# Clearing the semaphores of closed programs on five engines instead of one

## The edit

The loop over the semaphores in the closing block is cut into five, each with a stride of five through the list. GpSimd, SyncE, TensorE, ScalarE and VectorE each clear their fifth within the same block. The number of clears, of blocks and of barriers stays as it is.

```diff
             with self.nc.Block() as block:
                 @block.gpsimd
                 def _(pool):
-                    for s in self.sems:
+                    for s in self.sems[0::5]:
                         pool.sem_clear(s)
+
+                @block.sync
+                def _(sp):
+                    for s in self.sems[1::5]:
+                        sp.sem_clear(s)
+
+                @block.tensor
+                def _(pe):
+                    for s in self.sems[2::5]:
+                        pe.sem_clear(s)
+
+                @block.scalar
+                def _(sc):
+                    for s in self.sems[3::5]:
+                        sc.sem_clear(s)
+
+                @block.vector
+                def _(ve):
+                    for s in self.sems[4::5]:
+                        ve.sem_clear(s)
```

## The program it belongs to

```python
def first_block(x, c, ctx, ...):          # DEPTH = 1
    ...
    hc = modulate(rms_norm(ctx, norm1_g[l]), csh1, csc1)
    ...
    yx, _, _ = mixer_sublayer(hx, kc, vc, rope, ...)     # attention, hyena, fourier, merge
    x = x + g1 * yx
    h2 = modulate(rms_norm(x, norm2_g[l]), sh2, sc2)
    x = x + g2 * expert_choice_moe(h2, ...)              # 16 experts, 1024 -> 2048 -> 1024
    ...
    return rms_norm(x, final_g)
```

## Where the time went without the edit

| what | value |
|---|---|
| median of three runs | 2847.73 us (2846.51 to 2852.93) |
| the profiled execution | 2847.46 us, span 2845.7 us |
| TensorE matmuls busy | 2386.9 us (84%) |
| TensorE weight loads busy | 1664.0 us (58%) |
| VectorE busy | 823.0 us (29%) |
| ScalarE busy | 412.3 us (14%) |
| GpSimd busy | 23.5 us (1%) |
| moved from and to HBM | 253 GB/s over the span |

### One profiled run, no edit

How to read it: one execution, slowest core, us unless ns; L and a number is a source line. 1 busy time by engine, 2 the same in 40 slices (tenths; PEclk the granted TensorE clock), 3 DMA queues, 4 the chain that set the end, 5 groups by cost and what they waited for, 6 DMA issues and landing times. The chain is left out here.

```text
span 2845.7 us, 30567 instructions
## 1 busy us (share of the span) xinstructions
PE 2386.9 (84%) x12640; PEld 1664.0 (58%) x12640; DVE 823.0 (29%) x1514; ACT 412.3 (14%) x888; POOL 23.5 (1%) x21
## 2 busy tenths in 40 slices
PE   8997877556666566565999999899999999998998
PEld 4863752111112111112888878788888888697887
DVE  5335631100001000011542446331144424543001
ACT  2123020000000000002100325110010013441000
POOL 0000000000000000000000001000000000100000
PEclk9997979887788877887999999999999999999999
DMA  9710769999999999999884210086368632105430
GB/s 366 297 71 2 297 251 427 427 427 428 428 428 428 427 428 427 428 427 423 343 310 169 89 70 13 13 352 243 135 264 302 231 125 82 60 1 207 154 128 15
DMA packets 74914, 721.71 MB, mean 254 GB/s; under 512 B 8624, under 2 KB 11696, under 8 KB 13232
## 3 DMA queue, kind: packets, MB, share of 16 engines
q1 hardware_dynamic: 74800, 720.09, 62.5%
HBM read 719.01 MB, written 1.05 MB: 253 GB/s over the span
## 5 line engine op out<-in xcount | busy, mean ns | idle before, releaser
L1523 PE MATMUL bank<-pool 128*128 128x256 f32 x2720 | 596.2, 381 | 8.2 <-ACT pool L1450 8.2
L1523 PEld LDWEIGHTS bank<-pool 128*128 128x128 f32 x2720 | 516.4, 191 | 84.0 <-issue 14.3
L1114 PE MATMUL bank<-pool,moe_x_cur 128*32 128x512 f32 x1792 | 267.6, 733 | 147.9 <-DMA pool<-in_w_expert 147.5
L1555 PE MATMUL bank<-trunk_proj,pool 128*128 128x256 f32 x1408 | 306.4, 379 | 0.0
L1555 PEld LDWEIGHTS bank<-trunk_proj,pool 128*128 128x128 f32 x1408 | 266.6, 190 | 36.6 <-issue 0.8
L1114 PEld LDWEIGHTS bank<-pool,moe_x_cur 128*32 128x32 f32 x1792 | 54.7, 122 | 342.3 <-DMA pool<-in_w_expert 236.8
L1130 PE MATMUL bank<-pool,moe_hidT 128*32 128x512 f32 x896 | 152.4, 814 | 81.4 <-DMA pool<-in_w_expert 74.9
L1735 PE MATMUL bank<-pool 128*128 128x256 f32 x672 | 147.9, 379 | 0.0
L1282 DVE TENSOR_TENSOR moe_hid<-bank,moe_silu 128x512 f32<-128x512 f32 x16 | 11.1, 692 | 450.1 <-ACT moe_silu L1238 450.1
L1735 PEld LDWEIGHTS bank<-pool 128*128 128x128 f32 x672 | 127.5, 190 | 19.8 <-issue 2.6
L1130 PEld LDWEIGHTS bank<-pool,moe_hidT 128*32 128x32 f32 x896 | 28.8, 131 | 185.9 <-DMA pool<-in_w_expert 121.4
(11 more groups left out here) (583 smaller groups left out, 2412.1 us busy)
## 6 DMA issues: line engine op xcount, KB each, us to landing
pool<-in_w_expert SPq DMA_DIRECT2D x168, 2048.0 KB, 35.8
pool<-in_w_ff SPq DMA_DIRECT2D x132, 1024.0 KB, 6.9
pool<-in_w_ada SPq DMA_DIRECT2D x66, 1024.0 KB, 6.4
moe_more<-in_w_expert SPq DMA_DIRECT2D x24, 2048.0 KB, 36.5
pool<-in_w_in SPq DMA_DIRECT2D x40, 1024.0 KB, 4.9
pool<-in_w_mod SPq DMA_DIRECT2D x24, 1024.0 KB, 7.2
pool<-in_w_out SPq DMA_DIRECT2D x10, 1024.0 KB, 10.0
pool<-in_small SPq DMA_DIRECT2D x2, 2560.0 KB, 13.3
```

What stands on the lines that cost most here:

```text
L1114: mm = pe.matmul(ps[b][quarter[g], :], x_cur[:, u], w[:, b, g], start=u == 0, stop=u == up_panels - 1)
L1523: mm = pe.matmul(self.ps[p % 3][:, j * T:(j + 1) * T], w[:, j * KD + k], self.hT[:, k], start=k == 0, stop=k == KD - 1)
L1555: mm = pe.matmul(self.ps[3 + q % 2][:, 0:T], w, x[:, k], start=k == 0, stop=k == nk - 1)
```

## Expected

GpSimd's serial clears were taken to set the gaps where all engines wait. Of 21.7 us in one row, TensorE's share of 5.0 to 7.9 us stays and 14 to 17 go; 16 us taken: 2832 us, range 2826 to 2840.

## Timing with the edit

With the change the kernel takes 2820.65 us (median of 4 runs, 2819.76 to 2821.14), against 2850.33 us of the kernel before on the same chip (4 runs, 2846.51 to 2852.99). The runs of the kernel before lie in two groups, near 2848 and near 2853 us; the profiled ones are 2847.46 us before and 2821.14 us after, so the two traces explain 26.3 us of span (2845.7 to 2819.4), and the rest of the 29.7 us between the medians lies within that spread of before. What makes the two groups is not known.

The account below looks back on a forecast made before the run.

Parts of the forecast that it names:

- Where the gain would lie: At the 14 closings every engine waits for GpSimd's clears; all these gaps lie on the path to the end.
- The price of a clear on GpSimd: In the closings, 494 clears of 44 ns each on GpSimd, 21.7 us in one row.
- The price on the other engines: In the closings, not in the trace; TensorE's clear at 51 to 80 ns, its share 5.0 to 7.9 us.
- about 1 us be given back: Behind the closings, little of the gain was expected to be lost again, perhaps 1 us.
- The strongest way to the other side: At 300 ns per clear on another engine, 99 last 29.7 us, kernel about 2856 us; break-even 220 ns; slower: chance 0.04.

## Looking back

### Why the prediction was right in its direction and wrong in its size

**The main cause, outright.** The clears stood alone on the path to the end, and each held GpSimd for about 73 ns, not for the 44 ns that its row in the profile gives as duration. In the longest-but-one closing 124 clears started over 9.0 us. All 494 cost 36.1 us (by so much the gaps between the stages grew with every semaphore cleared twice, and the kernel took 2883.0 us against 2848.2). Spread over five engines, the gaps shrank from 39.2 to 16.8 us, which is 22.4 us of the 26.3 us by which the profiled span fell. Where one clear for a range of semaphores replaced the row of clears, the gaps sank to 7.0 us and the kernel to 2807.5 us.

**Where the gain would lie: right.** The forecast said that no engine works across the 14 closings, that GpSimd's clears set their length, and that the transfers in flight give little back. The traces agree: the stretch from the experts' first barrier to the next closing, in which the weights' transfers bound the work at some 428 GB/s, kept its length (943.7 us before, 943.5 after), and nothing that was won ahead of it was given back in it.

**The price of a clear on GpSimd: this is the step that failed.** The forecast multiplied the row's duration, 494 x 44 ns = 21.7 us. The clears in truth took 36.1 us, 14.4 us more. The number was there to be had: in the first closing GpSimd's first clear starts at 57.0 us and its drain at 60.0 us, with 42 clears between, 3.0 us / 42 = 71 ns.

**The price on the other engines: also too low.** The forecast took 51 to 80 ns for TensorE, from its 51 ns barrier event and so again from a duration, and 5.0 to 7.9 us for its share. TensorE's clears were 121 ns apart. With all 494 on TensorE alone the kernel took 2871.7 us, 23.6 us more than with GpSimd, as 494 x (121 - 73) ns = 23.7 us asks. Its 100 clears cost about 12 us with the change. The two errors pull against each other: 14.4 us too little on the clears that were there, some 4 us too little on what stays, taken from the upper end of the forecast. What remains of the changed gaps, 16.8 us, is those 12 us, 3.1 us of drains and barriers (39.2 - 36.1), and 1.7 us on top that were not taken apart; in three of the ten gaps another engine than TensorE clears last.

**What was not in the forecast: the clock.** The forecast let about 1 us be given back; in place of that, the work between the gaps took 3.9 us less. Of it 2.3 us are the stretches behind the two longest gaps (12.10 to 10.82 us and 11.85 to 10.82 us, from the first matmul behind the gap to the first of the feed-forward panels), where the mean granted clock over 10 us was 0.70 and 0.72 before and 0.83 after. That the slow stretch comes from TensorE's idleness in the gap, and not from the gap's length as such, was shown by leaving the gaps as long as before and filling them with 8 to 9 us of matmuls of no use: both stretches fell to 9.14 us at a clock of 1.00, and the kernel to a ratio of 0.9979. That the change itself brings these 2.3 us is not shown: with every semaphore cleared twice, behind gaps twice as long as before, the two stretches took 10.76 and 11.28 us, also less than before. By the Trainium skill (TensorE: Matmul & The Clock Gate, Part 1: The HAM clock gate) the throttled clock is the default and activity releases it; the traces agree, with 1.00 behind the filled gap and 0.70 behind the empty one of the same length. Of the other 1.6 us, 1.3 us are one place inside a stage, where TensorE had been idle for 2.4 us in both executions and the granted clock in the 6 us behind was 0.72 before and 1.00 after. The change touches nothing there, and nothing that the traces show ties this part to it; it may be chance of the two executions that were traced.

**The sum and the range.** Forecast were 16 us, to 2832 us, with 2826 us as the low end; 22.4 us came from the gaps and 3.9 us from the work between them, and 2847.5 - 26.3 = 2821.2 us is the profiled run. Even without the 3.9 us it would have been about 2825 us, below the range. The range allowed 22 us at most, as much as all 494 clears were thought to cost. It put its width into the unknown price on the four other engines and none into GpSimd's own price, which it took as read. The strongest way to the other side, a clear of 300 ns on one engine, did not come: the dearest was 121 ns, against a break-even that is in truth at 36.1 us / 99 = 365 ns.

### What to carry to other kernels

The duration of a clear, which only the engine's sequencer handles, was not what a row of them cost (44 ns against 73 ns on GpSimd, 56 ns against 121 ns on TensorE): divide the stretch over which they start by their number. Serial upkeep at the border of a stage was on every engine's path here, so count it in full; doing it in few instructions (20 range clears in place of 494 single ones, 2807.5 us) was worth more than spreading it over engines (2820.7 us), where the dearest engine's share is most of what stays. And a gap on TensorE costs more than its length when the clock falls in it, 2.7 to 3.0 us behind each gap of 10 us here.

### What the runs showed of the hardware that was not expected

- Clears of single semaphores start 58 ns apart on SyncE, 67 on ScalarE, 71 to 74 on GpSimd, 87 on VectorE and 121 ns on TensorE, with durations of 25, 41, 44, 54 and 56 ns in their rows. The barrier's events have yet other durations (17 ns on GpSimd, 51 on TensorE), and were no guide to either.
- A clear of a range takes longer the more semaphores it covers, but far less than single ones: one clear lasted 86 ns for 9 semaphores, 92 ns for 11, 108 ns for 13, 179 ns for 28 and 266 ns for 42. The closing of 124 semaphores took three of them, started between 1824.5 and 1825.0 us, with 200, 202 and 350 ns, and the whole gap was 1.05 us in place of 9.3 us.
- A longer idle time did not cost more clock. The stretch from the first matmul behind each of the two longest gaps to the first of the feed-forward panels took 9.14 us behind 1.4 us of idleness, 10.82 us behind 3.6 and 3.8 us, 12.10 and 11.85 us behind 9.6 and 10.3 us, but 10.76 to 11.37 us behind 15.6 to 20.4 us. Behind these two gaps the cost was between 1.6 and 3.0 us wherever the clock fell, and the idle length does not order it. The Trainium skill (TensorE: Matmul & The Clock Gate, Part 1: The HAM clock gate) says that the number of slow matmuls at the start of one and the same kernel differs from run to run. The order seen here is compatible with that, and no run here tests it.
- A float32 matmul of 128 columns of weights by 256 columns shows as two instructions on TensorE, about 0.22 us apart: 40 of them in the program were 80 in the trace, and 17.5 us.
